# Experts of a two-layer trunk: prompt products in three blocks per expert instead of five, and a raw-weight ring of 16 rows

### Which function is being tuned?

```python
aff = softmax(einsum('btd,de->bte', h, w_router))
gate, idx = top_k(aff.swapaxes(1, 2), 2 * T // 16)
xg = h[idx]
a, u = xg @ w_gate, xg @ w_up               # per expert
y = (silu(a) * u) @ w_down                  # per expert
out = zeros.at[idx].add(y * gate)
```

### Which lines change?

The gate and up products of the prompt are made for rows 0 to 3 behind row 4, and for rows 4 to 7 behind row 7, instead of in blocks of two, two and four. The down products are one block of eight rows behind the last plain product. The first half of the next expert's tokens is turned right behind the first block, the second half right ahead of the second one. The ring of raw rows has 16 places instead of 14, here and where the first rows are loaded ahead of the experts.

```diff
-RAW_ROOM = 14
+RAW_ROOM = 16
...
                 for k in range(KD):
                     big(Y, (hT_high, hT_low), e, "d", k)
-                    if k == 5:
-                        small_rows(e, range(0, 4), True)
-                small_rows(e, range(4, KD), True)
+                small_rows(e, range(0, KD), True)
...
                     if e and k == 2:
                         turn_hp(e - 1)
-                    if e + 1 < E and k in (4, 6):
-                        turn_tokens(e + 1, (k - 4) // 2)
-                    if k in (3, 5):
-                        small_rows(e, range(k - 3, k - 1), False)
+                    if k == 4:
+                        small_rows(e, range(0, 4), False)
+                        if e + 1 < E:
+                            turn_tokens(e + 1, 0)
+                if e + 1 < E:
+                    turn_tokens(e + 1, 1)
                 small_rows(e, range(4, KD), False)
                 if e:
                     down(e - 1)
```

### Where does the old version spend its time?

The page is one execution under the profiler, slowest core; times in us unless marked ns, Lnnn a source line. Parts: engine busy times, 40 slices in busy tenths (PEclk is TensorE's granted clock), DMA queues, the critical chain, the costliest instruction groups (busy, mean ns, idle before and its releaser), DMA issues. The chain is left out here.

```text
span 3896.8 us, 60341 instructions
## 1 busy us (share of the span) xinstructions
PE 3354.4 (86%) x24369; PEld 2505.5 (64%) x24369; DVE 2313.2 (59%) x3530; ACT 1729.9 (44%) x2640; POOL 663.6 (17%) x544
## 2 busy tenths in 40 slices
PE   5979969677869999999699965887879599999994
PEld 1459945456646666666599954666767366666663
DVE  5253333685578787887521443444663778788884
ACT  2131145212346556666311133657863365666653
POOL 0011041442100000000110001507841000110000
PEclk8989979898979999999899987888989799999997
DMA  4143187435448888888344238017554578888775
GB/s 175 81 157 100 53 275 229 138 92 175 162 170 288 291 293 289 292 290 286 126 132 126 73 111 291 18 38 229 150 162 146 186 288 290 294 291 285 282 278 205
DMA packets 364074, 763.50 MB, mean 196 GB/s; under 512 B 88616, under 2 KB 204887, under 8 KB 361608
## 3 DMA queue, kind: packets, MB, share of 16 engines
q1 hardware_dynamic: 343530, 699.73, 50.6%
q0 software_dynamic: 17648, 59.50, 6.3%
q10 hardware_dynamic: 2618, 0.40, 0.1%
HBM read 640.89 MB, written 119.29 MB: 195 GB/s over the span
## 5 line engine op out<-in xcount | busy, mean ns | idle before, releaser
L2599 DVE TENSOR_TENSOR moe_w_low<-ffn_w,moe_w_high 128x1024 fp32r<-128x1024 f32 x768 | 896.4, 1219 | 88.5 <-ACT moe_w_high L2524 83.3
L2524 ACT ACTIVATE moe_w_high<-ffn_w 128x1024 fp32r<-128x1024 f32 x768 | 779.0, 1053 | 193.2 <-DMA ffn_w<-moe_w_gate 121.5
L2450 PE MATMUL moe_small<-ffn_w,ffn_xpT 128*16 128x512 f32 x2048 | 238.3, 594 | 0.0
L2428 PE MATMUL moe_G<-moe_w_high,moe_xT_high 128*128 128x512 f32 x512 | 185.4, 443 | 16.1 <-DVE moe_xT_low L2562 9.4
L2376 POOL DMA_INDIRECT scratch_x<-moe_ys,keep_slot_s x32 | 50.6, 1581 | 865.0 <-DVE moe_ys L2591 865.0
L224 PE MATMUL proj_mm<-proj_hT_low,proj_w_high 128*128 128x384 f32 x576 | 193.2, 335 | 0.0
L224 PE MATMUL proj_mm<-proj_hT_high,proj_w_low 128*128 128x384 f32 x576 | 193.1, 335 | 0.0
L224 PE MATMUL proj_mm<-proj_hT_high,proj_w_high 128*128 128x384 f32 x576 | 193.1, 335 | 0.0
L224 PE MATMUL proj_mm<-proj_w_high,proj_hT_high 128*128 128x416 f32 (+1 forms) x504 | 177.7, 352 | 12.6 <-POOL proj_hT_low L344 8.3
L224 PE MATMUL proj_mm<-proj_w_high,proj_hT_low 128*128 128x416 f32 (+1 forms) x504 | 176.5, 350 | 0.0
L224 PE MATMUL proj_mm<-proj_w_low,proj_hT_high 128*128 128x416 f32 (+1 forms) x504 | 175.2, 348 | 0.0
(11 more groups left out here) (500 smaller groups left out, 7094.1 us busy)
## 6 DMA issues: line engine op xcount, KB each, us to landing
ffn_w<-moe_w_gate SPq DMA_DIRECT2D x256, 512.0 KB, 5.7
ffn_w<-moe_w_up SPq DMA_DIRECT2D x256, 512.0 KB, 7.1
ffn_w<-moe_w_down SPq DMA_DIRECT2D x256, 512.0 KB, 5.6
attnrun_m_w<-w_ada SPq DMA_DIRECT2D x40, 1024.0 KB, 5.3
scratch_spec<-front_room SPq DMA_DIRECT2D x8, 1536.0 KB, 5.1
scratch_conv<-proj_zf POOLq DMA_DIRECT2D x24, 512.0 KB, 2.9
hyena_spec<-scratch_spec SPq DMA_DIRECT2D x32, 384.0 KB, 3.5
scratch_tm<-proj_tm SPq DMA_DIRECT2D x45, 208.0 KB, 1.9
```

Of the source, the lines that this page charges most:

```text
L2428: mm = nc.tensor.matmul(bank[:, half, :], stat[a][:, k, :], cut[b][:, half * BANK:(half + 1) * BANK], start=k == 0 and i == 0, stop=k == K ...
L2450: nc.tensor.matmul(out, stat, w, start=k == 0, stop=k == KD - 1, tile_position=(0, 32 * q)).then_inc(small_done, 1)
L2524: nc.scalar.activation(w_high[n % CUT_ROOM][:], raw_rows(wall, n), ACT.Copy).then_inc(w_up, 1)
L2599: nc.vector.tensor_tensor(w_low[n % CUT_ROOM][:], raw_rows(wall, n), w_high[n % CUT_ROOM][:].bitcast(F32), ALU.subtract).then_inc(w_cut, 1)
```

### How long did it take before?

| | |
|---|---|
| median of 3 runs | 3896.93 us (3892.12 to 3901.11) |
| span of the profiled execution | 3896.8 us |
| TensorE busy | 3354.4 us (86%) |
| VectorE busy | 2313.2 us (59%) |
| ScalarE busy | 1729.9 us (44%) |
| GpSimd busy | 663.6 us (17%) |
| DMA traffic | 763.50 MB, mean 196 GB/s |

### What was predicted before the run?

The prediction took TensorE, busy throughout the expert phases, to set the pace. From 3897 us it took 26 saved and added 22 given back, 3893, and chose 3892 us, range 3872 to 3903.

### Did it help?

Run time stayed within half a per cent, up by 0.32%.

The changed kernel took 3910.01 us (median of 8 runs, 3905.73 to 3916.49), the kernel before in the same comparison 3897.46 us (3892.12 to 3905.40). The ratio is 1.0032, with a 95% interval of 1.0020 to 1.0043; the medians lie 12.5 us apart, and the changed kernel is the slower one. The profiled execution of the changed kernel spans 3905.3 us, 8.5 us more than that of before.

The account below looks back on a forecast made before the run.

Parts of the forecast that it names:

- Fewer prompt blocks save 0.8 us per expert: Expert phases, TensorE: two fewer prompt-block switches (0.5 us) plus two turns sharing a switch; 26 us in all.
- merger: Joining two prompt blocks on TensorE: 0.13 us saved in the blocks, about 0.25 us with the product behind.
- Turns beside a block: Two turns of tokens per expert on TensorE share a prompt block's switch, estimated to save 0.15 us each.
- The late turn costs 0.8 us at the sixth down row, in 14 experts per layer: Down products: second turn 2.9 us later delays VectorE's cut; TensorE waits about 0.8 us per expert, 22 us given back.
- slack of 2.0: Sixth down row's cut on VectorE: ready at 3441.2, needed by TensorE at 3443.2, before the change.
- All 32 experts save, 28 give back: Two layers: 0.8 us saved in each of 32 experts, 26 us; 22 us lost in 14 experts per layer.
- Two more ring places give nothing by themselves: Raw rows: two more places let rows arrive ahead of later releases; TensorE did not wait for rows, so no gain.

### Why was the prediction wrong?

The prediction said 3892 us, within 3872 to 3903; measured were 3910.01 us, against 3897.46 before.

The main cause of the slower time is the second turn of the next expert's tokens, moved behind the last plain product. VectorE starts its fixed chain on it later and is late with the sixth down row. TensorE waits 0.84 us there in 28 of 32 experts, 23.5 us in all, and it waits 2.2 us longer at the second expert of each layer. With that turn alone put back into its early place the changed kernel took 3878.29 us, 0.9946 of before. With the late turn alone put into the kernel before it took 3931.42 us, 1.0078 of before.

The forecast had this mechanism. It failed in what it added up: the wait at the down row was priced without its restart, the longer wait at the second expert was left out, and the larger ring was put at nothing. From the first gate product to the last result, both layers together, the experts took 1547.3 us before, 1555.2 changed, and 1522.4 changed but with the turn back in its early place. So the three blocks save 24.9 us, where 26 were forecast, and the late turn costs 32.8, where 22 were forecast.

Point by point:

- *Fewer prompt blocks save 0.8 us per expert.* Right in sum. With the early turn it is 0.83 (47.29 to 46.46 us from expert to expert). The split of the term was off. A merger was put at 0.25 us, and the one in the down part saved 0.35 (15.03 to 14.68 us). Turns beside a block were to save 0.15 us each, yet the gate and up part took only 0.05 us less when the second one stood beside its block than when it stood away from it (31.73 and 31.78). The missed part of a merger is ahead of the block: the first matmul of a block starts 0.54 us behind the start of the product ahead, where neighbours stand 0.46 apart, and behind the block the first product takes 0.57 to the next. The Trainium skill's page "TensorEngine Tiling (Array Packing)", section "Key Properties", says that changing the tiling mode drains TensorE. By that page each block of column tiles pays at both ends, and the trace agrees with 0.08 us ahead and 0.11 behind.
- *The late turn costs 0.8 us at the sixth down row, in 14 experts per layer.* Right in place, and the wait is 0.84 us, at that row, in those experts, and nowhere else among them. It was reached by a shift of 2.8 us (forecast 2.9) against a slack of 2.0. But the products behind the wait start another 0.17 us late, so the cost in the down part is 1.01 us, and the distance from expert to expert is 47.42 us against 46.46 with the early turn: 0.96 us, 26.9 in 28 experts, where the forecast had 22. Saving and cost do not cancel in a steady expert: 47.42 us against 47.29.
- *All 32 experts save, 28 give back.* Here the sum left something out. The first expert of a layer was counted as saving. It has the same turn, but no down products behind it that hide VectorE's work on the tokens. TensorE waits there for the split tokens, 5.5 us instead of 3.36, in both layers: 2.2 us more per layer, more than that expert saves. From the first expert's start to the third's took 87.60 and 86.99 us in the two layers, against 86.75 and 83.07, 4.8 us more. The gap between the layers' numbers is partly TensorE's clock: behind the wait in the second layer the changed kernel's products started 0.85 us apart at a granted clock of 0.50 (the 1.2 GHz level), those of before at about 0.46 and a granted clock of 1.00 (the 2.4 GHz level).
- *Two more ring places give nothing by themselves.* Wrong. TensorE indeed did not wait for rows within the experts, but the ring also sets how many rows are loaded ahead in the stage before. Ring 16 alone, in the kernel before, took 3908.16 us against 3901.61, 1.0017 of it (1.0008 to 1.0027). The two rows lie ahead of the 1 KB write of the prompt's slots. It is waited for 8.5 instead of 5.9 us, and in the changed kernel the experts start 2.2 and 2.5 us later after their slots are ready than before, 4.6 us in all. With the last two rows held back until the slots were read back that wait fell to 6.3 us, but the rows then collided with the gather of the prompt tokens, and the kernel took 3903.82 us, ratio 1.0016. The chain from the two rows to the late start is shown in the traces; whether it is the whole cost of the larger ring is open.

The write of the slots stood in a queue of its own. Its last packet ended within 0.03 us of the last weight packet in both layers of all seven traces (at 1082.50 and 1082.48 before, at 1086.82 and 1086.79 with ring 16). The Trainium skill's page "DMA: Bandwidth & Descriptors", section "Queues, rings and completion order", says that each DMA engine takes turns between its queues, packet by packet. By that rule a small write in a queue of its own need not wait until all the bulk rows are through; here its end moved with theirs, so the measurement decides: count the rows ahead in full.

The parts, read from the one trace of each kernel, are 3.1 us in the 26 steady steps, 4.8 from the first expert's start to the third's in the two layers, nothing from the last expert's start on, and 4.6 ahead of the experts: 12.5 us, as the medians say. So close a sum is partly luck. The two profiled executions themselves differ by 8.5 us, since the other stages were 4.1 us shorter in the changed kernel's, and runs of one kernel lie up to 19 us apart. Taken against the mean of three traces with 14 places, and not against one, the part ahead of the experts is nearer to 4 us. The changed kernel with a ring of 14 gives a check: 3905.72 us, 1.0013 of before (1.0002 to 1.0024), where the parts without the one of the ring would give 1.0020. Not run was the kernel that these findings point to, with three blocks, the early turn and 14 places.

### What carries over to other kernels?

When a producer's step is moved in one engine's order, follow the consumer's whole fixed chain from it to the next thing the first engine needs, and compare with its slack: here 2.8 us later against a slack of 2.0 gave the wait of 0.84 us almost exactly. Add what the restart behind the wait costs, here 0.17 us. Then do the same for the first and last rounds, which lack the work that hides the step in the steady ones. A ring's length is also a prefetch depth: look at what small transfer is issued right behind the prefetch and who waits for it.

### What was not expected of the hardware?

A 1 KB write issued by GpSimd beside bulk loads of SyncE was waited for 5.9 to 7.1 us with 14 rows of 512 KB loaded ahead, and 8.5 to 8.9 us with 16, in both layers of six traces. Its first packet moved 1.3 us after the issue with 14 rows and 3.4 to 3.5 us after it with 16, and its last one ended with the last of the rows, within 0.03 us. TensorE's clock after a wait at the second expert was not the same from case to case: behind 3.36 us it was at the 1.2 GHz level in the first layer of the kernel before (granted clock 0.50, products 0.85 us apart) and at the 2.4 GHz level in the second (granted clock 1.00, products 0.46 apart).
